# Expert rows found a step earlier, token scaling split between two engines, and small moves of TensorE's work

**Profile.** The page is one execution under the profiler, slowest core; times in us unless marked ns, Lnnn a source line. Parts: engine busy times, 40 slices in busy tenths (PEclk is TensorE's granted clock), DMA queues, the critical chain, the costliest instruction groups (busy, mean ns, idle before and its releaser), DMA issues.

```text
span 1540.4 us, 21339 instructions
## 1 busy us (share of the span) xinstructions
PE 1512.7 (98%) x7528; PEld 1246.1 (81%) x7528; DVE 1231.1 (80%) x1366; ACT 1082.8 (70%) x1327; POOL 63.4 (4%) x78
## 2 busy tenths in 40 slices
PE   9999999999999999999999999999999999999997
PEld 6878788887888877888888888888888888888886
DVE  5556655546457669999999999999999999999997
ACT  5655644445354568778878888888888888888886
POOL 5000000000000000000000000000000000000130
PEclk9999999999999999999999999999999999999999
DMA  9901645686430439999999999999999999999980
GB/s 344 319 0 55 219 164 180 203 300 222 164 110 1 174 128 355 393 389 382 378 379 361 389 381 375 382 379 374 383 374 369 388 377 363 389 369 380 391 344 28
DMA packets 203418, 448.96 MB, mean 291 GB/s; under 512 B 6346, under 2 KB 37156, under 8 KB 203300
## 3 DMA queue, kind: packets, MB, share of 16 engines
q1 hardware_dynamic: 199648, 431.93, 76.8%
q0 software_dynamic: 3280, 15.73, 2.6%
q10 hardware_dynamic: 436, 0.57, 0.1%
HBM read 442.45 MB, written 9.96 MB: 294 GB/s over the span
## 4 chain that ended last, share of the span: by engine, by line
PE 91%; DVE 3%; DMA 3%; ACT 2%; issue 1%; POOL 0%; POOLq 0%; ACTq 0%; DVEq 0%
PE ps L1392 18%; PE ps L1387 18%; PE ps L1389 18%; PE ps L753 8%; PE ps L756 8%; PE ps L761 8%; DMA h<-token_rows,row_of 3%; PE ps L928 2%; PE ps L1415 1%; PE ps L890 1%; PE ps L862 1%; PE ps L1175 1%; PE ps L723 1%; PE ps L936 1%; PE ps L1369 0%
## 5 line engine op out<-in xcount | busy, mean ns | idle before, releaser
L2592 DVE TENSOR_TENSOR w_lo<-ring,w_hi 128x1024 fp32r<-128x1024 f32 x672 | 810.5, 1224 | 57.2 <-ACT w_hi L1896 18.1
L1896 ACT ACTIVATE w_hi<-ring 128x1024 fp32r<-128x1024 f32 x672 | 711.7, 1061 | 176.3 <-PE ps L1392 176.3
L1387 PE MATMUL ps<-w_hi,x_hi 128*128 128x512 f32 x896 | 354.0, 395 | 0.0
L1389 PE MATMUL ps<-w_hi,x_lo 128*128 128x512 f32 x896 | 349.0, 390 | 0.0
L1392 PE MATMUL ps<-w_lo,x_hi 128*128 128x512 f32 x896 | 276.6, 390 | 1.0 <-DVE w_lo L2592 0.9
L1997 DVE TENSOR_TENSOR f_w_lo<-ring,f_w_hi 128x1024 fp32r<-128x1024 f32 (+1 forms) x139 | 169.0, 1223 | 116.4 <-ACT f_w_hi L1520 116.0
L1520 ACT ACTIVATE f_w_hi<-ring 128x1024 fp32r<-128x1024 f32 (+1 forms) x139 | 145.2, 1053 | 117.7 <-PE ps L761 117.5
L1392 PEld LDWEIGHTS ps<-w_lo,x_hi 128*128 128x128 f32 x896 | 167.9, 188 | 37.7 <-DVE w_lo L2592 2.3
L1389 PEld LDWEIGHTS ps<-w_hi,x_lo 128*128 128x128 f32 x896 | 168.5, 188 | 33.2
L1387 PEld LDWEIGHTS ps<-w_hi,x_hi 128*128 128x128 f32 x896 | 168.3, 188 | 33.3
L753 PE MATMUL ps<-f_w_hi,hT_hi 128*128 128x512 f32 (+2 forms) x448 | 172.8, 388 | 1.4 <-DVE hT_lo L2007 1.4
(11 more groups left out here) (315 smaller groups left out, 1248.4 us busy)
## 6 DMA issues: line engine op xcount, KB each, us to landing
ring<-in_moe_w_gate SPq DMA_DIRECT2D x56, 2048.0 KB, 9.7
ring<-in_moe_w_up SPq DMA_DIRECT2D x56, 2048.0 KB, 10.3
ring<-in_moe_w_down SPq DMA_DIRECT2D x56, 2048.0 KB, 9.6
ring<-in_ffn_w_gate SPq DMA_DIRECT2D x11, 1024.0 KB, 5.5
ring<-in_ffn_w_up SPq DMA_DIRECT2D x11, 1024.0 KB, 8.0
ring<-in_ffn_w_down SPq DMA_DIRECT2D x11, 1024.0 KB, 5.2
ring<-in_w_in_ab SPq DMA_DIRECT2D x4, 2048.0 KB, 13.2
ring<-in_w_in_c SPq DMA_DIRECT2D x4, 2048.0 KB, 13.8
```

What stands on the lines that cost most here:

```text
L1387: pe.matmul(ps[:, bnk, :], hi, w_h, start=first_ and (bnk != part.open), stop=False, skip_group_check=True)
L1389: pe.matmul(ps[:, bnk, :], lo, w_h, start=False, stop=False, skip_group_check=True)
L1896: sc_.activation(w_hi[:, high_e.k % STAGES, :], raw(slot, q), ACT.Copy).then_inc(hi_ready, 1)
L2592: ve.tensor_tensor(w_lo[:, st, :], raw(slot, q), w_hi[:, st, :].bitcast(F32), ALU.subtract).then_inc(lo_ready, 1)
```

**Starting point.**

| what | value |
|---|---|
| median of 3 runs | 1544.02 us (1541.2 to 1545.48) |
| the profiled execution: time, span | 1542.42 us, 1540.4 us |
| TensorE (PE) busy | 1512.7 us, 98% |
| VectorE (DVE) busy | 1231.1 us, 80% |
| ScalarE (ACT) busy | 1082.8 us, 70% |
| chain that ended last | PE 91%, DVE 3%, DMA 3%, ACT 2% |

**Reference program.**

```python
for layer in range(DEPTH):
    h = rmsnorm(x, norm_g[layer, 0])
    x = x + (pool_moba_mixer if layer % 2 == 0 else nsa_mixer)(h, ...)
    h = rmsnorm(x, norm_g[layer, 1])
    x = x + memory_cross_attention(h, mem_n, xa_wq[layer], xa_wkv[layer], xa_wo[layer])
    h = rmsnorm(x, norm_g[layer, 2])
    x = x + (swiglu if layer % 2 == 0 else moe_swiglu)(h, ...)

def moe_swiglu(h, router_w, wg, wu, wd):
    logits = (h @ router_w).astype(jnp.float32)
    top_val, top_idx = lax.top_k(logits, TOP_K)
    w = jax.nn.softmax(top_val, axis=-1)
    gate = jnp.sum(one_hot(top_idx, N_EXPERTS) * w[..., None], axis=-2)
    out = 0
    for e in range(N_EXPERTS):
        out = out + gate[..., e:e + 1] * swiglu(h, wg[e], wu[e], wd[e])
    return out
```

**Patch.**

- `choose`, `find_rows` and the reading of the row numbers run one step earlier in each expert.
- The product with gain and root in one VectorE instruction per half of the tokens, in steps 1 and 2 of the first expert, becomes a VectorE product with the gain in the router stage and a ScalarE product with the root in steps 1 and 2.
- In the first expert the transpose of step 0's activations comes behind the first part of step 1 instead of ahead of it.
- In the first cross-attention three matmuls of zeros run before the first turn of the result.
- The last probability block of each self-attention goes to PSUM bank 0 instead of 4, without waiting for bank 4.
- Five of the 16 matmuls of `hidden(1, 0)` run before the first NSA scores.

```diff
             def turn(blocks, full, done, b, width=P, rows_=P):
-                bank_free(full, done)
+                if b in (4, 5):
+                    bank_free(full, done)
...
-            def turn_probs(a, buf, is_causal, between=None, only=None):
+            def turn_probs(a, buf, is_causal, between=None, only=None, last=False):
...
-                    if by_dve(is_causal, tt, kc):
+                    if last and tt == kc == 1:
+                        turn(blocks, act_turn_full, act_turn_done, 0)
+                    elif by_dve(is_causal, tt, kc):
                         dve_turn(blocks)
...
                 def turn_y(tt):
+                    if layer == tt == 0:
+                        keep_going(3, 3)
                     pe.wait_ge(heads_ready, t.next(heads_ready))
...
-            def hidden(v, hh):
-                if hh == 0:
+            def hidden(v, hh, js=range(16)):
+                if hh == js[0] == 0:
...
-                for j in range(16):
+                for j in js:
...
             nsa_turn_k(0)
+            hidden(1, 0, range(0, 5))
...
             nsa_scores(0)
             nsa_turn_q(1)
-            hidden(1, 0)
+            hidden(1, 0, range(5, 16))
...
-            def e_wide(bnk, fresh=False):
+            def e_wide(bnk, fresh=False, behind_first=None):
                 for q in range(PARTS):
+                    if q == 1 and behind_first is not None:
+                        behind_first()
...
+            def first_turn():
+                pe.wait_ge(totals_taken, 1)
+                e_turn()
...
-                    e_wide(4, first_ and s == 0)
+                    e_wide(4, first_ and s == 0, first_turn if first_ and s == 1 else None)
...
-                    if s == 0 and first_:
-                        pe.wait_ge(totals_taken, 1)
-                    e_turn()
+                    if s or not first_:
+                        e_turn()
...
-                    if s == LAST - 1 and not last_:
+                    if s == LAST - 2 and not last_:
                         find_rows()
...
+            def scale_tokens(tt):                                # ScalarE
+                sc_.wait_ge(tokens_gained, tt + 1)
+                sc_.activation(h[:, tt, :], h[:, tt, :], ACT.Copy, scale=rstd[:, tt:tt + 1]).then_inc(tokens_ready, 1)
...
                     if s or not first_:
                         e_save_turned()
+                    if first_ and s in (1, 2):
+                        scale_tokens(s - 1)
...
+            ve.wait_ge(gains_loaded, 16 * 2)                     # VectorE, router stage
+            for tt in range(TT):
+                ve.tensor_tensor(h[:, tt, :], xs[:, tt, :], moe_g[:, :], ALU.mult).then_inc(tokens_gained, 1)
             ve.wait_ge(dve_turn_full, t.next(dve_turn_full))
...
-            def scale_tokens(tt):                                # VectorE
-                ve.wait_ge(gains_loaded, 16 * 2)
-                ve.scalar_tensor_tensor(h[:, tt, :], xs[:, tt, :], rstd[:, tt:tt + 1], moe_g[:, :], ALU.mult, ALU.mult).then_inc(tokens_ready, 1)
...
-                    if first_ and s in (1, 2):
-                        scale_tokens(s - 1)
...
+                    if s == LAST - 2 and not last_:
+                        choose(it + 1)
                     if s == LAST - 1 and not last_:
-                        choose(it + 1)
-                    if s == LAST and not last_:
                         ve.wait_ge(row_of_full, t.next(row_of_full))
```

More of the change, by code:

```diff
@@ L330, in build @@
         selT_full, selT_ready = sem("selT_full"), sem("selT_ready")
-        tokens_ready = sem("tokens_ready")
+        tokens_ready, tokens_gained = sem("tokens_ready"), sem("tokens_gained")
         rows_stored, row_of_full, row_of_ready, rows_landed = (sem("rows_stored"), sem("row_of_full"), sem("row_of_ready"),
@@ L1071, in _ @@
             moba_weighted(1)
-            turn_probs(2, probs[0], True)
+            turn_probs(2, probs[0], True, last=True)
             moba_y(1)
@@ L1247, in nsa_probs_turn @@
             def nsa_probs_turn(a, only=None):
-                turn_probs(nsa + a, nsa_probs[a % 2], True, only=only)
+                turn_probs(nsa + a, nsa_probs[a % 2], True, only=only, last=a == 7)
             def nsa_y(m):
@@ L1501, in step, with turned_block @@
                 sc_.wait_ge(act_step, t.next(act_step))
-            def turned_block(dst, n=512, rows_=P, scale=1.0):
+            def turned_block(dst, n=512, rows_=P, scale=1.0, bank=4):
                 sc_.wait_ge(act_turn_full, t.next(act_turn_full))
-                sc_.activation(dst, ps[0:rows_, 4, 0:n], ACT.Copy, scale=scale).then_inc(act_turn_done, 1)
+                sc_.activation(dst, ps[0:rows_, bank, 0:n], ACT.Copy, scale=scale).then_inc(act_turn_done, 1)
             def arrived(slot, loads=1):
@@ L1583, in exps, with turn_probs @@
                     ins.then_inc(probs_ready, 1)
-            def turn_probs(to, is_causal):
+            def turn_probs(to, is_causal, last=False):
                 for k, (tt, kc) in enumerate(blocks_of(is_causal)):
@@ L1590, in turn_probs @@
                     elif not by_dve(is_causal, tt, kc):
-                        turned_block(to[:, slot_of(is_causal, k), :])
+                        turned_block(to[:, slot_of(is_causal, k), :], bank=0 if last and tt == kc == 1 else 4)
             def y_high(ks):
@@ L1717, in _ @@
             high(7, 0)
-            turn_probs(pT, True)
+            turn_probs(pT, True, last=True)
             y_high(slice(4, 6))
```

**Forecast.** TensorE, busy for 98% of the span, was taken to bound the kernel, with only short waits and one clock dip to win back. The terms summed to minus 6 us, giving 1538 us, range 1533.5 to 1543.

**Effect.** Run time stayed within half a per cent, down by 0.49%.

The changed kernel takes 1535.86 us (1535.38 to 1537.09 in 6 runs), the kernel before 1544.34 us (1541.2 to 1546.51 in 6 runs). The medians differ by 8.5 us. The ratio of the runs is 0.9951 with a 95% interval of 0.994 to 0.9961, which is 7.6 us faster, at least 6.0 and at most 9.3. The profiled executions differ by 6.9 us of span, 1540.4 against 1533.5 us.

A forecast was written before the change was run, and what follows sets the result against it.

The forecast's parts named there:

- Late rows: Expert turns: TensorE waits for gathered rows in four of seven; asking one step earlier removes that, minus 2.5 us.
- the gather would then have time enough: Expert turns: asked one step, some 16 us, earlier, the gather needs only about 8 us to land.
- The clock in the first cross-attention: First cross-attention: three zero matmuls fill a 0.9 us wait; if the clock then holds, minus 1.7 us.
- Five matmuls moved ahead of the first NSA scores: Before the first NSA scores: hidden-layer matmuls needed later anyway fill a wait of 0.9 us, minus 0.8 us.
- The first expert: First expert's turn: a 0.9 us activation wait hides behind one part of weights; half counted, minus 0.5 us.
- The added bank for the last probability block: Last probability turn of self-attention: a fourth bank is worth perhaps 0.5 us.
- The products with the gain put into the router stage: Router stage: two VectorE products of about 1.25 us fill 2.39 us idle, delaying the chain by 0.1 us at most.

**Why the prediction came true, and which of its terms were off.**

The forecast was 1538 us, 6 us less than before, and 1535.86 us were measured, 8.5 us less, in the forecast range of 1533.5 to 1543. The main cause is that the gathered rows of the next expert now land before TensorE wants them. With that edit alone the kernel took 1538.61 us where the kernel before took 1541.86 in the same set of runs, 3.25 us less (2.0 to 4.8); with all the other edits and without this one it took 1539.13 us, 2.73 us less (1.7 to 4.5). So the rows are the largest single part, and the other edits together bring nearly as much. In the trace of the whole change 3.74 of the 6.9 us are won after the first expert's step 1, with the rows the only edit there that a wait of TensorE hung on.

By the traces, 3.74 us for the rows and the terms below come to 6.4 us, near the 6 of the forecast. That is partly luck: the rows, the first expert and the five moved matmuls won 1.7 us more than their terms, and the clock and the added bank 1.3 us less.

Term by term:

- *Late rows, forecast 2.5 us: mis-sized, 3.25 us with the edit alone.* The sum took the waits that the trace counts on TensorE's matmuls, in four of the seven turns. The distances between the row transposes show more: six of them took 716.81 us in the kernel before and 713.35 after, 3.46 us, plus 0.28 us ahead of the first. The rows were late in all seven turns. A late row transpose also loses the overlap of its weight load with the matmuls ahead, which the trace books on the weight load: for the same rows it counts 5.4 us of waits there, and 2.5 us on the matmuls. With the rows in time the first load starts 0.23 us ahead of the first transpose (797.08 and 797.31), before they start together (801.99). From the last pass ahead of the transposes to the first behind them it took 1.31 to 2.58 us before, and 1.24 to 1.25 us with only the rows found earlier. The whole is variable: in the traces of three kernels that find the rows at the old step (the kernel with all other edits, the kernel before, and the one with only the scaling split) the six distances were 2.16, 3.46 and 4.57 us above those of the changed kernel, and the counted waits, over all seven transposes, 0.8, 2.5 and 3.0 us. That the gather would then have time enough was right: its row numbers stand 25 us before the transpose instead of 9 (771.76 to 797.31, against 672.45 to 681.73), and the gathers of the changed kernel took 7.8 to 9.1 us. The Trainium skill, in DMA: Bandwidth & Descriptors, section Rules for kernel authors, says to issue a DMA early and to wait on its semaphore late; the trace agrees, with no wait counted in seven turns.
- *The clock in the first cross-attention, forecast 1.7 us: mis-sized, 0.9 us in the trace, and not in every execution.* The kernel before had TensorE idle for 0.87 us ahead of the first turn of the result, and the granted clock was 0.87 in the stretch of 4 us that holds this wait and 0.71 in the next one, with matmuls 0.43 us apart in place of 0.23, which is the lower of the two clock levels, 1.2 GHz. From the matmul behind that wait to the next turn of x it took 7.36 us, after the change 6.44 us at 1.00 throughout. The estimate multiplied the missing clock by the stretch, and part of that stretch was not bound by TensorE: at full clock TensorE waits for VectorE there, 0.18 us at 165.0 and 0.23 us at 167.1 us. And the dip is no fixed price: with only the scaling split, the idle time was 0.88 us, the clock stayed at 1.00, and the same way took 6.43 us; with only the rows found earlier the clock fell to 0.80 and 0.77 and it took 7.67 us. So the three matmuls of zeros can win 0.9 to 1.2 us where the dip falls, and in three traces with them it didn't; with one trace of three without them at full clock too, that it is the zeros that hold the clock is likely and not shown. The Trainium skill, in TensorE: Matmul & The Clock Gate, Part 1, calls the number of slow matmuls at the start of a kernel run-variable for one and the same kernel. In the middle of these kernels the traces show the like: two dips in three traces without the zeros, of three kernels that are the same up to there.
- *Five matmuls moved ahead of the first NSA scores, forecast 0.8 us: right, 0.97 us.* The 0.90 us wait for ScalarE is filled with work that is done anyway.
- *The first expert, forecast 0.5 us: mis-sized, 0.82 us, and wrong in cause.* The step gave the gain to the transpose that was moved behind the first part and left the relief of VectorE unpriced. With the scaling split alone, the way from the activations' product to the second part fell from 3.65 to 2.69 us; with the whole change but the transpose in its old place it was 2.69 us as well, and with the transpose moved 2.81 us. So the relief of VectorE wins all of it, 0.96 us, and the moved transpose trades a wait of 0.88 us for one of 1.01 us. This is a gain at its place in the trace: in the whole time the scaling split alone didn't show, 1541.98 us against 1541.86.
- *The added bank for the last probability block, guessed at 0.5 us: failed, nothing.* The transposes no longer wait for ScalarE, but the next ones, in VectorE's bank, wait longer. In MoBA a wait of 0.34 us became one of 0.44 us on VectorE, and the lead stayed at 0.43 us from before the attention to behind it (119.29 against 118.86 us). In NSA the wait on VectorE grew from 0.43 to 0.96 us, and the lead was 2.28 us at the second scores and 2.29 at the output projection.
- *The products with the gain put into the router stage, forecast to delay it by 0.1 us at most: right, 0.01 us.* The two took 2.35 us in a gap of 2.39 us.

The rest is scatter: 0.44 us of lead in the profiled pair stands before any edit acts. By medians the difference is 8.5 us; in a second set of runs the rows alone and the other edits alone sum to 6.0, and the kernel with all edits but the moved transpose was 5.5 us faster. The medians of the changed kernel and of that one are close, 1535.86 and 1536.32 us, while the kernel before has 1544.34 us in the first set and 1541.86 us in the second. That its late rows and its clock dip vary is shown; that they alone make these 2.5 us isn't.

The added bank, the zeros and the five moved matmuls were not tried alone; what is said of them comes from the traces.

**What to carry to other kernels.**

A transfer that lands only just in time can cost more than its waits counted on matmuls (here 3.5 us over six turns, against 2.5 counted over seven), and a varying amount: compare the distance between two repeats of the same instruction with and without it. Before hiding one engine's wait, look which engine ends the next one: here the transpose that was moved, and the bank that was added, only led to a longer wait for VectorE's next result, while taking a pass from VectorE at that spot won about 1 us. Moving work that is done anyway into a wait is a gain that could be read off the row of the wait (0.90 us waited, 0.97 us won).

**What the hardware showed that was not expected.**

An idle time of TensorE of 0.87 to 0.88 us at the same place was followed by a clock dip in two of three traces, with a granted clock of 0.71 to 0.87, and by none in the third. Seven gathers of 128 rows each took 7.7 to 10.3 us in one execution of the kernel before, beside a weight stream of about 380 GB/s, and in the traces of three kernels that find the rows at the same step the time lost to late rows went from 2.2 to 4.6 us. One trace of each is kept, so how much of that lies between executions of one kernel is open.
